# Sums of squares on four column groups of the TensorE array, gathered by a selecting product

**Profiler page.** One profiled execution on the slowest core, in us unless ns is written; L12 is line 12 of the kernel. 1 busy time (PEld: TensorE's weight loads), 2 busy tenths in 40 slices (PEclk: granted clock), 3 DMA queues, 4 the chain that ended last, 5 costly groups with the idle time before them and its releaser, 6 DMA issues. The chain is left out here.

```text
span 918.5 us, 20827 instructions; the slowest of 8 cores (900.9 to 918.5 us)
## 1 busy us (share of the span) xinstructions
PE 817.3 (89%) x8370; PEld 742.5 (81%) x8370; DVE 539.3 (59%) x1462; ACT 442.1 (48%) x1054; POOL 89.5 (10%) x112
## 2 busy tenths in 40 slices
PE   3837889899999999899897898799798999999996
PEld 1427888898989999889897888576594999999994
DVE  2147676765857766567786821554455777754443
ACT  2067465646645475453644521454443566643331
POOL 3004131212121122110000000000000000000000
PEclk9668899899999999989999999679897999999997
DMA  8744323222141210102234210746672366655521
GB/s 254 208 114 123 99 73 67 71 40 63 36 90 48 42 34 23 40 1 42 72 77 108 70 19 1 221 131 182 193 224 80 97 182 184 192 182 174 184 92 47
DMA packets 142898, 96.08 MB, mean 105 GB/s; under 512 B 48493, under 2 KB 134810, under 8 KB 142802
## 3 DMA queue, kind: packets, MB, share of 16 engines
q1 hardware_dynamic: 142802, 94.74, 37.0%
HBM read 87.20 MB, written 7.39 MB: 103 GB/s over the span
## 5 line engine op out<-in xcount | busy, mean ns | idle before, releaser
L95 PE MATMUL proj_ps<-h_hi,w_in_hi 128*128 128x260 f32 (+1 forms) x640 | 195.0, 305 | 13.4 <-DVE h_lo L1267 12.0
L96 PE MATMUL proj_ps<-h_lo,w_in_hi 128*128 128x260 f32 (+1 forms) x640 | 185.6, 290 | 0.0
L97 PE MATMUL proj_ps<-h_hi,w_in_lo 128*128 128x260 f32 (+1 forms) x640 | 184.8, 289 | 0.0
L95 PEld LDWEIGHTS proj_ps<-h_hi,w_in_hi 128*128 128x128 f32 x640 | 125.5, 196 | 16.5 <-issue 13.7
L96 PEld LDWEIGHTS proj_ps<-h_lo,w_in_hi 128*128 128x128 f32 x640 | 125.3, 196 | 0.7
L97 PEld LDWEIGHTS proj_ps<-h_hi,w_in_lo 128*128 128x128 f32 x640 | 125.1, 196 | 0.0
L2544 DVE TENSOR_TENSOR w_lo<-w_raw,w_hi 128x1024 fp32r<-128x1024 f32 x64 | 78.3, 1225 | 55.9 <-ACT w_hi L2476 55.9
L1072 DVE SCALAR_TENSOR_TENSOR chunk_convolved<-chunk_read,taps,chunk_convolved 128x256 f32<-128x256 f32 x204 | 96.9, 475 | 3.4
L867 ACT ACTIVATE chunk_read<-proj_ps 128x260 f32<-128x260 f32 (+1 forms) x72 | 27.9, 387 | 132.7 <-PE proj_ps L97 132.5
L2476 ACT CAST w_hi<-w_raw 128x1024 fp32r<-128x1024 f32 x64 | 66.6, 1042 | 44.1 <-PE out_ps L97 44.1
L1069 DVE TENSOR_SCALAR chunk_convolved<-chunk_read,taps 128x256 f32<-128x256 f32 x68 | 23.8, 350 | 101.0 <-ACT chunk_read L867 90.1
(11 more groups left out here) (507 smaller groups left out, 1811.4 us busy)
## 6 DMA issues: line engine op xcount, KB each, us to landing
w_raw<-in_w_up SPq DMA_DIRECT2D x16, 1024.0 KB, 7.3
w_raw<-in_w_down SPq DMA_DIRECT2D x16, 1024.0 KB, 6.0
w_in_raw<-in_w_in SPq DMA_DIRECT2D x22, 512.0 KB, 4.0
p_w_ada_cols<-in_w_ada SPq DMA_DIRECT2D x4, 2048.0 KB, 17.4
w_ada_cols<-in_w_ada SPq DMA_DIRECT2D x8, 1024.0 KB, 6.4
oT<-in_x_prompt SPq DMA_DIRECT2D x14, 512.0 KB, 3.6
w_in_raw<-in_w_ada SPq DMA_DIRECT2D x8, 512.0 KB, 4.6
decayed_gram_scratch<-al SPq DMA_DIRECT2D x8, 512.0 KB, 3.6
```

Of the source, the lines that this page charges most:

```text
L95: nc.tensor.matmul(out, whi, mhi, start=first, stop=False)
L96: nc.tensor.matmul(out, whi, mlo, start=False, stop=False)
L97: return nc.tensor.matmul(out, wlo, mhi, start=False, stop=last)
```

**Starting point.**

| | us |
|---|---|
| median of three runs | 923.6 (921.08 to 929.64) |
| profiled execution: span of the slowest core, core 5 | 918.5 |
| spans of the 8 cores | 900.9 to 918.5 |
| PE busy, core 5 | 817.3 (89%) |
| DVE / ACT / POOL busy | 539.3 / 442.1 / 89.5 |
| mean granted PE clock, core 5 | 0.930 of full |

**Reference program.**

```python
def l2norm(x):
    return x * lax.rsqrt(jnp.sum(x * x, axis=-1, keepdims=True) + EPS)

qa = l2norm(qa.reshape(b, t, 4, 128)) * (128 ** -0.5)
ka = l2norm(ka.reshape(b, t, 4, 128))          # keys enter the delta rule
...
mix = jnp.concatenate([o_a, o_b], axis=-1) @ w_o
x = x + gate_m * rmsnorm(mix, g_post_mix)      # norm 0 of the last stage
h = rmsnorm(x, g_pre_ffn) * (1 + scale_f) + shift_f     # norm 1
y = jnp.square(jax.nn.relu(h @ w_up)) @ w_down
x = x + gate_f * rmsnorm(y, g_post_ffn)        # norm 2
```

**Patch.** Both kinds of sum now run in four column groups. In the front, `krows`/`qrows` (`sum_rows`) take, for each head h, 32 columns of ones as the stationary operand and the head's 256 squares as the moving one, and write to partitions 32h to 32h+31 of bank PB: 4 matmuls. ACT copies the 128x256 result to `square_sums_by_head` (`sqr`). `ksum`/`qsum` then multiply, for each token tile, that tile (stationary) with the four columns 0, 32, 64, 96 of the identity: 2 matmuls of 4 columns, which leave the same 8 columns of PB as before. `ksum` moves in the rank from ahead of `spread` and `wu` to behind them; `krows` stands where `ksum` stood. `qsum` moves to step 71. ACT's squares of the next block wait for `krows` where they waited for `ksum`. In the last stage, slice d goes to column group d mod 4 (slices 0 to 3 start the accumulation, 4 to 7 end it), DVE copies the whole 128x260 with no arithmetic, the product that turns it by token uses `pick`'s first column in place of a single one, so it adds the four groups as well, and the scale and epsilon move into the two small DVE operations behind it.

```diff
         put(n0 + 4, "spread", b, 0)
+        put(n0 + 6, "krows", b)
         put(n0 + 6, "ksum", b)
...
-    put(FIRST[LASTB] + SLOTS + HA + 2, "qsum", LASTB)
+    put(FIRST[LASTB] + SLOTS + HA + 2, "qrows", LASTB)
+    put(FIRST[LASTB] + SLOTS + HA + 3, "qsum", LASTB)
...
-    order = ("split", "mod_turn", "cumsum", "ksum", "y16", ..., "spread", "wu",
-             "gram", "mod", "z16", "turn")
+    order = ("split", "mod_turn", "cumsum", "krows", "y16", ..., "spread", "wu",
+             "ksum", "gram", "mod", "z16", "turn")
...
-                def sums(task, b, count, at):
+                def sum_rows(task, b, count):
 
                     out = claim("PB", task, b)
                     pe.wait_ge(s_sqr, count)
+                    for h in range(HA):
+                        last = mm(out[quarter(h), BA:BA + OWN], k["ones"][:, 0:B32], sqs[:, h, :], start=True, stop=True)
+                    last.then_inc(full["PB"], 1)
+
+                def sums(task, rows_of, b, at):
+
+                    out = claim("PB", task, b)
+                    after("PB", rows_of, b)
                     for tt in range(NO):
-                        for h in range(HA):
-                            i = at + tt * HA + h
-                            last = mm(out[:, i:i + 1], sqs[:, h, tile(tt)], k["ones"][:, 0:1], start=True, stop=True)
+                        last = mm(out[:, at + tt * HA:at + tt * HA + HA], sqr[:, tile(tt)], ident[:, 0:P:B32], start=True, stop=True)
                     last.then_inc(full["PB"], 1)
...
+                def sum_rows(task, b):            # ACT
+                    src = filled("PB", task, b)
+                    if task == "qrows" or b > 0:
+                        act.wait_ge(full["PB"], nth["PB"]["ksum", b if task == "qrows" else b - 1] + 1)
+                    a.copy(sqr[:], src[:, BA:BA + OWN]).then_inc(read["PB"], 1)
...
                     pe.wait_ge(s_sq, which * KD + d + 1)
-                    return mm(ps[0:1, 0, 0:OW], k["ones"][:, 0:1], sq[:, d, :], start=(d == 0), stop=(d == KD - 1), skip_group_check=True)
+                    at = B32 * (d % 4)
+                    return mm(ps[at:at + B32, 0, 0:OW], k["ones"][:, 0:B32], sq[:, d, :], start=(d < 4), stop=(d >= 4), skip_group_check=True)
...
-                        last = mm(ps[0:n, 0, OW + i:OW + i + 1], mean[:, at:at + n], k["ones"][0:1, 0:1], start=True, stop=True)
+                        last = mm(ps[0:n, 0, OW + i:OW + i + 1], mean[:, at:at + n], k["pick"][:, 0:1], start=True, stop=True)
...
-                    v.tensor_scalar(mean[:], ps[0:1, 0, 0:OW], 1.0 / D, EPS, ALU.mult, ALU.add).then_inc(s_row0, 1)
+                    v.tensor_copy(mean[:], ps[:, 0, 0:OW]).then_inc(s_row0, 1)
                     dve.wait_ge(s_col, which + 1)
-                    v.tensor_copy(ms[:, 0:NO], ps[:, 0, OW:OW + NO])
-                    v.tensor_copy(ms[0:NS, NO:], ps[0:NS, 0, OW + NO:OW + NO + 1]).then_inc(s_ms, 1)
+                    v.tensor_scalar(ms[:, 0:NO], ps[:, 0, OW:OW + NO], 1.0 / D, EPS, ALU.mult, ALU.add)
+                    v.tensor_scalar(ms[0:NS, NO:], ps[0:NS, 0, OW + NO:OW + NO + 1], 1.0 / D, EPS, ALU.mult, ALU.add).then_inc(s_ms, 1)
```

More of the change, by code:

```diff
@@ L417, in front_plan @@
         put(j - 2 if j < SLOTS else FIRST[LASTB] + j - SLOTS + 1, "split", j)
-    put(FIRST[LASTB] + SLOTS + HA + 2, "qsum", LASTB)
-    order = ("split", "mod_turn", "cumsum", "ksum", "y16", "y32", "y64", "z64", "chain", "mt", "kfactors", "ba", "ba_turn", "z32", "xsquare", "xscale", "xturn", "spread", "wu",
-             "gram", "mod", "z16", "turn")
+    put(FIRST[LASTB] + SLOTS + HA + 2, "qrows", LASTB)
+    put(FIRST[LASTB] + SLOTS + HA + 3, "qsum", LASTB)
+    order = ("split", "mod_turn", "cumsum", "krows", "y16", "y32", "y64", "z64", "chain", "mt", "kfactors", "ba", "ba_turn", "z32", "xsquare", "xscale", "xturn", "spread", "wu",
+             "ksum", "gram", "mod", "z16", "turn")
     rank = lambda task: order.index(task[0]) if task[0] in order else len(order)
@@ L450, in front @@
         bat = m.sb("baT", [4 * HA, OWN + NS])
+        sqr = m.sb("square_sums_by_head", [P, OWN])
         sqs = m.sb("chunk_squares", [P, HA, OWN])
@@ L482, in front @@
         plan = front_plan()
-        USES = {"xturn": ("PX",), "ba": ("PB",), "ba_turn": ("PB",), "mod": ("PB",), "mod_turn": ("PB",), "cumsum": ("PB",), "ksum": ("PB",), "qsum": ("PB",), "spread": ("G0",), "gram": ("G2", "G3"),
+        USES = {"xturn": ("PX",), "ba": ("PB",), "ba_turn": ("PB",), "mod": ("PB",), "mod_turn": ("PB",), "cumsum": ("PB",), "krows": ("PB",), "qrows": ("PB",), "ksum": ("PB",), "qsum": ("PB",), "spread": ("G0",), "gram": ("G2", "G3"),
                 "y16": ("G2",), "z16": ("G3",), "y32": ("G2",), "z32": ("G3",), "y64": ("G2",), "z64": ("G3",),
@@ L818, in _ @@
                 does = {"chunk": chunk, "xturn": xturn, "ba": ba_logits, "ba_turn": ba_turn, "mod": mod, "mod_turn": mod_turn, "cumsum": cumsum, "spread": spread, "gram": gram,
-                        "ksum": lambda b: sums("ksum", b, squares(FIRST[b] + HA), 40), "qsum": lambda b: sums("qsum", b, squares(N), 48),
+                        "krows": lambda b: sum_rows("krows", b, squares(FIRST[b] + HA)), "qrows": lambda b: sum_rows("qrows", b, squares(N)),
+                        "ksum": lambda b: sums("ksum", "krows", b, 40), "qsum": lambda b: sums("qsum", "qrows", b, 48),
                         "y16": level_y16, "z16": level_z16, "y32": level_y32, "z32": level_z32, "y64": level_y64, "z64": level_z64,
@@ L894, in square @@
                         if c % 4 == 0 and b > 0 and c == 4:
-                            act.wait_ge(full["PB"], nth["PB"]["ksum", b - 1] + 1)
+                            act.wait_ge(full["PB"], nth["PB"]["krows", b - 1] + 1)
                         if c == 0:
-                            act.wait_ge(full["PB"], nth["PB"]["ksum", b] + 1)
+                            act.wait_ge(full["PB"], nth["PB"]["krows", b] + 1)
                         a.activation(sqs[:, c % 4], place(n), ACT.Square).then_inc(s_sqr, 1)
@@ L1033, in _ @@
                 does = {"chunk": chunk, "xsquare": xsquare, "xscale": xscale, "xturn": xturn, "ba": ba_logits,
+                        "krows": lambda b: sum_rows("krows", b), "qrows": lambda b: sum_rows("qrows", b),
                         "magnitude": magnitude, "softplus": softplus, "split": split, "cumsum": cumsum, "spread": spread,
@@ L2290, in out_and_mlp @@
         mrow = m.sb("gate_rows", [P, LG, 2 * P])
-        mean = m.sb("meansq_row", [1, OW])
+        mean = m.sb("square_sum_rows", [P, OW])
         ms, rt = (m.sb(x, [P, NO + 1]) for x in ("meansq_by_token", "rrms_by_token"))
```

**Estimate beforehand.** PE was taken to bound the front and the down pieces. Savings of 2.9 us (front), 1.3, 1.0 and 1.2 (norms) sum to 6.4, so 923.6 becomes 917.2 us; range 911.5 to 922.5.

**Effect.** Faster: a run takes 0.89% less time than it did.

The changed kernel took 912.2 us (median of 20 runs, 908.0 to 930.6) beside 921.5 us for the kernel before (20 runs, 916.5 to 987.1). The ratio is 0.9911, with a 95% interval of 0.9891 to 0.9931: 0.9% less, 8.2 us (6.4 to 10.0). I had forecast 917.2 us, a ratio of 0.9931. The time lies inside my range, but the gain was larger than my 6.4 us.

The account below looks back on a forecast made before the run.

Parts of the forecast that it names:

- A key or query sum: Front, PE: row sums 0.57 us and ksum 0.43, 1.10 with 0.10 for entering groups, against 1.71; 0.61 less at nine places.
- The copy: Front, ACT's copy ahead of ksum: finished before PE arrives, with two microseconds of cover, 0.3 us in blocks 0 and 1.
- What the saving runs into: Front, PE's waits for inverse blocks from DRAM: they swallow part of the 5.5 us saved, leaving 2.9.
- Norm 0: Last stage's first norm: 1.3 us less, not 2.4, because DVE, still scaling, is the next to be late.
- Norm 1: Last stage's second norm: 1.0 us less, with ACT's pace of squares next.
- Norm 2: Last stage, three pairs of sums between down pieces: 0.39 us less each, 1.2 in all; nothing at the last pair.
- a rival that rather takes time back: Around the second norm: less PE activity lengthens the half-clock stretch into the up pieces, total 919.6 us; chance 0.20.
- The starting point: The kernel before: a median of 923.6 us, from which the forecast saving of 6.4 us was subtracted.

Follow-up runs that it names:

- e4: The changed kernel with ksum ranked right behind krows instead of behind spread and wu; ratio to the kernel before 0.9951.
- e8: The changed kernel with only the store and load of the inverse blocks one chunk earlier in SP's order, 7 inversion steps kept; ratio to the kernel before 0.9877.
- e10: The kernel before with only the store and load of the inverse blocks one chunk earlier in SP's order; ratio to the kernel before 0.9968.
- e1: The changed kernel with the last stage's norms put back as before, so only the front's part of the change; ratio to the kernel before 0.9941.
- e3: The changed kernel again with no edit; ratio to the kernel before 0.9919.
- e2: The kernel before with only the last stage's norms changed, the front as before; ratio to the kernel before 0.9956.
- e11: The kernel before with only the query sum in four column groups, key sums and norms as before; ratio to the kernel before 1.0004.
- e9: e8 once more with more rounds: the changed kernel with the inverse blocks' store and load one chunk earlier; 906.5 us, ratio to the kernel before 0.9860.
- e5: The kernel before with 8 inversion steps per chunk instead of 7 and the inverse blocks' store and load one chunk earlier; ratio to the kernel before 1.0006.
- e6: The changed kernel with 8 inversion steps per chunk instead of 7 and the inverse blocks' store and load one chunk earlier; ratio to the kernel before 0.9982.
- e7: The changed kernel with 8 inversion steps per chunk instead of 7, the inverse blocks' store and load in their old place; ratio to the kernel before 0.9982.
- e12: The changed kernel with krows and qrows products filling all 128 partitions instead of separate column groups, so norms are wrong; ratio to the kernel before 1.0011.

**Why the prediction was right, and where it was off.**

*A key or query sum.* I had 0.57 for the row sums; they take 0.57. I had 0.43 for `ksum`; it pays 0.22 on its way in and 0.36 to the next start, 0.58 where a row of full-width work would go on after 0.03: about 0.55 in all. In place of 0.61 the steps with a sum save 0.47 and the step behind them 0.1. My gross sum of 5.5 would be 5.0 by that.

*The copy.* Its cover held, as worked out; e4 shows what it was worth.

*What the saving runs into.* I let the waits swallow 2.6 of 5.5 us. They grew from 7.7 us to 10.2, 9.5 and 8.8 in three kernels with the change, so they took 1.8 of 5.0. The mechanism was right, and e8 to e10 bear it out. By place I was partly off: block 0's wait grew by about 0.6, as said, block 7's by 0.8 where I had 0.5, and block 4's, for which I had 0.6, not at all. The step with block 7's key sum grew from 7.8 to 8.5 us; I had 0.43 for it. Net I had 2.9; the profiled fronts of three kernels with the change (after, e1, e3) are 2.8 us shorter than those of three without (before, e2, e11). That the two agree so well is partly luck: the stall described below and other steps of the front moved by up to 1 us either way, and my sum had none of them.

*Norm 0.* Forecast 1.3; from the last product of the output projection to DVE's copy it is 3.9 us before and 2.5 after on every core: 1.4 less, and DVE is next, as said. *Norm 1.* Forecast 1.0; from one copy to the next 12.30 and 11.53, mean of the cores: 0.8 less, the one term of the norms that was too big. The end did move up to 1.1 us behind the start of the last square, as said. But I had read the start from core 5 alone, and the cores of before are of two kinds. Five have 6.8 us at 1.2 GHz between the two copies and take 12.8 to 12.9 us; there 0.9 was to be had (12.0 in after). Three have 3.4 us of it and take 11.3 to 11.4, as such cores do in after; there it was 0.1. *Norm 2.* Forecast 1.2; 95.34 us of down pieces became 94.18. With some 0.15 behind the last piece the norms give 3.4 where I had 3.5.

*The term that I had left out* lies between the front and the norms. The front gave 2.8 us and the norms 3.4, close to my 2.9 and 3.5; what the measured 8.2 has over my 6.4 is the 1.9 us by which the stage between them is shorter in the traces, which I had at nothing since no line of it changes. It goes with a higher clock, which I had as a rival that rather takes time back: 0.9425 on average in the 18 compared runs of after against 0.939, by the slope above 2.3 us. The clock is up in the front's half (0.942 in e1) and hardly in the norms' (0.939 in e2), and it is highest in the two fastest kernels (0.945 and 0.946 in e8 and e9), but not where the waits for the inverse blocks are shortest (0.939 to 0.941 in e5, e6 and e7). The rival's own place, the second norm, shows no longer stretch at 1.2 GHz: from the first norm's sum to the down pieces it is 12.5 us as a mean of the five kernels with the old norms and 11.4 of the nine with the new. That shorter work raises the clock is only argued; no kernel here changes the clock alone.

*The starting point* was a little high too: 923.6 us was the median of three runs, 921.5 that of 20.

What stays open: why the stage between the front and the norms is shorter and the clock higher with the front's change, and the stall described below.

**What to carry to other kernels.**

A sum over partitions that needs only a few columns should be spread over the column groups, provided the gathering product stands where other work already hides the copy between them; put right behind, it costs the whole saving. Before counting a saving on one engine, list the next waits on that engine whose end doesn't move with it, and ask what makes them late; here one line of DMA order behind such a wait was worth 3.3 to 4.7 us (1.5 to 2.4 at equal clock), a quarter to a half of the change. And removing work also removes cover: eight inversion steps cost the kernel before about 2 us (e5 against e10) and the one after 5 to 7 (e7 against e3).

**What the runs showed that I had not expected.**

In every kernel with the new key sums, on all eight cores, PE stops for 0.5 to 1.5 us inside chunk 26, always ahead of the same product, with nothing that the profile names as its cause; no kernel with the old ones has it (step 26 is 5.8 us long there, 6.7 to 7.0 here as a mean over the cores). In turn step 18 lost 0.5 us. Core 1 of after:

```profile
225.45 0.39 PE L96 MATMUL proj_ps<-h_lo,w_in_hi 128*128 128x260 f32 x1 [1.20 <-issue]
```

e12, which has as many PE instructions as the changed kernel but whose key sums last longer than the old ones, has the stall; e11, with the old key sums, does not. So it goes with the program and not with the time that the sums save; what in the program brings it is not shown. Net of step 18 it cost the change about 0.5 us, which my sum didn't hold. Step 20 is longer too with the new key sums, 9.8 to 10.5 us against 9.0 to 9.4.
